# Second layer: order of the squares of q and k, sums of squares of y on ScalarE, and the last low parts behind y's scaling

## The edit

In the attention stage ScalarE's second square is issued right behind VectorE's first sum, and the root right behind the second sum; VectorE takes the first sum ahead of the index keys. TensorE issues three units, not two, ahead of the transposes of q and k, and three, not four, ahead of the first turn of the probabilities. In the state-space stage the squares of y and their sums go from VectorE to ScalarE, one pair late. One high and low part and two products with the gates go from the end of that block into the next block; there, some high and low parts change places with the merging.

```diff
 # attention, ScalarE
                     S.done(act, act.activation(sq2[:], qkv[:, 0, 0:NH * HD], ACT.Square), sm("head_sq"))
-                    take(2)
+                    act.wait_ge(sm("head_sums"), 1)
+                    S.done(act, act.activation(sq2[:], qkv[:, 1, 0:NH * HD], ACT.Square), sm("head_sq"))
+                    take(1)
+                    act.wait_ge(sm("head_sums"), 2)
+                    S.done(act, act.activation(ssum[:], ssum[:], ACT.Sqrt), sm("head_rms"))
+                    take(1)
                     act.wait_ge(sm("i_turned"), 1)
...
-                    act.wait_ge(sm("head_sums"), 1)
-                    S.done(act, act.activation(sq2[:], qkv[:, 1, 0:NH * HD], ACT.Square), sm("head_sq"))
-                    act.wait_ge(sm("head_sums"), 2)
-                    S.done(act, act.activation(ssum[:], ssum[:], ACT.Sqrt), sm("head_rms"))
-                    take(2)
+                    take(3)
                     act.wait_ge(sm("q_turned"), 1)
...
                     exps(1)
-                    take(2)
+                    take(1)
                     turned(1, P0[:, :, 0:P])
 # attention, TensorE
                     mm.then_inc(sm("i_turned"), 1)
-                    give(2)
+                    give(3)
                     pe.wait_ge(sm("i_ready"), 1)
                     pe.wait_ge(sm("q_rotated"), TT)
...
                     scores(1)
-                    give(4)
+                    give(3)
                     pe.wait_ge(sm("i_scored"), 2)
 # attention, VectorE (head_sums(t) is the sum of sq2 and its scaling, as before)
                     V.link(dve, dve.tensor_scalar(wix[:], idt[:, :, 320:324], IH ** -0.5 * ID ** -0.5, None, ALU.mult))
+                    head_sums(0)
                     dve.wait_ge(sm("dev_ready"), 1)
...
-                    for t in range(TT):
-                        dve.wait_ge(sm("head_sq"), t + 1)
...
+                    head_sums(1)
                     dve.wait_ge(sm("head_rms"), 1)
 # state space, ScalarE
+                    def square(i):
+                        c, g = PAIRS[i]
+                        act.wait_ge(sm("zs_used"), i + 1)
+                        S.done(act, act.activation(squares[:], y[:, c, g * GW:(g + 1) * GW], ACT.Square,
+                                                   accum_out=gs[:, c, g:g + 1]), sm("squared"))
...
                             make_high(act, U_ZS + f + 2)
+                            if i and f % 2 == 1:
+                                square(i - 1)
                             fill_made(act, f)
...
                     S.done(act, act.activation(inh[:], azT[:], ACT.Copy), sm("in_high"))
+                    make_high(act, U_ATT + 2)
+                    square(len(PAIRS) - 1)
                     act.wait_ge(sm("gs_ready"), 1)
                     S.done(act, act.activation(gs[:], gs[:], ACT.Sqrt), sm("gs_rms"))
-                    for u in range(U_ATT + 2, U_SSM):
-                        make_high(act, u)
 # state space, VectorE
                         V.done(dve, dve.tensor_tensor(y[:, c, gw], y[:, c, gw], zs[:, c, :], ALU.mult), sm("zs_used"))
-                        V.link(dve, dve.tensor_tensor(t5[:], y[:, c, gw], y[:, c, gw], ALU.mult))
-                        V.link(dve, dve.tensor_reduce(gs[:, c, g:g + 1], t5[:], AX.X, ALU.add))
-                    V.done(dve, dve.tensor_scalar(gs[:], gs[:], 1.0 / GW, EPS, ALU.mult, ALU.add), sm("gs_ready"))
                     dve.wait_ge(sm("in_high"), 2)
                     V.done(dve, dve.tensor_tensor(inl[:], azT[:], inh[:].bitcast(F32), ALU.subtract), sm("in_low"))
+                    dve.wait_ge(sm("squared"), len(PAIRS))
+                    V.done(dve, dve.tensor_scalar(gs[:], gs[:], 1.0 / GW, EPS, ALU.mult, ALU.add), sm("gs_ready"))
...
-                    for u in range(U_ATT + 2, U_SSM):
-                        make_low(dve, u)
-                    for f in range(16, 18):
...
-                        V.done(dve, dve.tensor_tensor(m2, m2, ps[:, 4 + f % 2, :], ALU.mult), sm("att_gated"))
+                    make_low(dve, U_ATT + 2)
 # last block, TensorE
                     turn(range(4))
+                    pe.wait_ge(sm("att_gated"), 2)
                     unit_by_columns(pe, U_ATT + 2, 4, None, (inh, inl))
 # last block, ScalarE (VectorE likewise with make_low, and with gated(16) and gated(17) ahead of the loop)
                     for i in range(8):
+                        if i == 2:
+                            make_high(act, U_ATT + 3)
...
-                        for u in (U_SSM + 2 * m + 4, U_SSM + 2 * m + 5):
-                            if u < U_OUT + 2:
-                                make_high(act, u)
+                        if m < 3:
+                            make_high(act, U_SSM + 2 * m + 4)
                         act.wait_ge(sm("mer_ready"), m + 1)
                         S.done(act, act.activation(tile2(inh, m), tile2(mer, m), ACT.Copy), sm("mh_ready"))
+                        if m < 3:
+                            make_high(act, U_SSM + 2 * m + 5)
```

More of the change, by code:

```diff
@@ L2012, in _, with head_sums @@
                 def _(dve):
+                    def head_sums(t):
+                        dve.wait_ge(sm("head_sq"), t + 1)
+                        V.link(dve, dve.tensor_reduce(ssum[:, t, :], sq2[:].rearrange("p (h d) -> p h d", h=NH), AX.X,
+                                                      ALU.add))
+                        V.done(dve, dve.tensor_scalar(ssum[:, t, :], ssum[:, t, :], 1.0 / HD, EPS, ALU.mult, ALU.add),
+                               sm("head_sums"))
                     for t in range(TT):
@@ L2133, in two_layers @@
             t5 = sb("t5", [P, GW], at=pj)
+            squares = sb("squares", [P, GW], at=pj)
             gs = sb("gs", [P, TT, SG], at=pj)
@@ L2168, in _ @@
                 def _(sp):
-                    for u in range(U_ZS + 2, U_SSM + 3):
+                    for u in range(U_ZS + 2, U_SSM + 2):
                         load_unit(sp, u)
@@ L2367, in _ @@
                 def _(sp):
-                    for u in range(U_SSM + 3, len(UNITS2)):
+                    for u in range(U_SSM + 2, len(UNITS2)):
                         load_unit(sp, u)
@@ L2464, in gated @@
                         V.done(dve, dve.tensor_tensor(m2, m2, ps[:, 4 + f % 2, :], ALU.mult), sm("att_gated"))
+                    gated(16)
+                    gated(17)
                     for i in range(8):
+                        if i == 2:
+                            make_low(dve, U_ATT + 3)
                         if i == 4:
@@ L2481, in _ @@
                             make_low(dve, U_SSM + 3)
-                        for u in (U_SSM + 2 * m + 4, U_SSM + 2 * m + 5):
-                            if u < U_OUT + 2 and m < 3:
-                                make_low(dve, u)
+                        if m < 3:
+                            make_low(dve, U_SSM + 2 * m + 4)
                         dve.wait_ge(sm("u_used"), U_SSM + 2 * m + 2)
@@ L2490, in _ @@
                                sm("ml_ready"))
+                        if m < 3:
+                            make_low(dve, U_SSM + 2 * m + 5)
                     for u in range(U_OUT + 2, U_OUT + 4):
```

## What the kernel has to compute

```python
h = rms_norm(x, norm_g[l]) * (1.0 + scale[:, None, :]) + shift[:, None, :]
proj = h @ w_in[l]
(q, k, v, z_att, q_idx, k_idx, w_idx, z_ssm, xbc, dt_raw, gate_logits) = jnp.split(proj, pts, axis=-1)
q = partial_rope(rms_norm(q.reshape(bsz, s, 8, 128), q_norm_g[l]), cos_a, sin_a)
k = partial_rope(rms_norm(k.reshape(bsz, s, 2, 128), k_norm_g[l]), cos_a, sin_a)
q_idx = partial_rope(q_idx.reshape(bsz, s, 4, 64), cos_i, sin_i) * (64 ** -0.5)
k_idx = partial_rope(layer_norm(k_idx, idx_k_ln_g[l], idx_k_ln_b[l])[:, :, None, :], cos_i, sin_i)[:, :, 0, :]
o_att = sparse_attention(q, k, v, q_idx, k_idx, w_idx) * jax.nn.silu(z_att)   # top 64 keys of each query
y_att = o_att @ w_branch_att[l]
xbc = jax.nn.silu(causal_depthwise_conv_2(xbc, conv_w[l], conv_b[l]))
y = ssd(xs, dt, a, bm, cm) + d_skip[l][:, None] * xs                          # 2 chunks x 4 groups of 8 heads
y = y.reshape(bsz, s, 2048) * jax.nn.silu(z_ssm)
y = rms_norm(y.reshape(bsz, s, 4, 512), ssm_norm_g[l].reshape(4, 512)).reshape(bsz, s, 2048)
y_ssm = y @ w_branch_ssm[l]
merged = jax.nn.sigmoid(g_att) * y_att + jax.nn.sigmoid(g_ssm) * y_ssm
x = x + gate[:, None, :] * (merged @ w_out[l])
```

## Where the time went without the edit

| what | before |
|---|---|
| median of three runs | 1830.21 us |
| the profiled execution's own time, and its span | 1831.8 us, 1830.0 us |
| mean granted TensorE clock | 0.978 |
| TensorE busy | 1727.2 us, 94% |
| VectorE busy | 562.6 us, 31% |
| ScalarE busy | 410.7 us, 22% |
| granted clock, 1460 to 1480 us | 0.74 |
| granted clock, 1480 to 1720 us | 1.00 in every stretch of 20 us |
| granted clock, 1720 to 1740 us | 0.84 |
| TensorE busy, 1480 to 1560 us | 79.95 of 80 us |

### One profiled run, no edit

One profiled execution on the slowest core, in us unless ns is written; L12 is line 12 of the kernel. 1 busy time (PEld: TensorE's weight loads), 2 busy tenths in 40 slices (PEclk: granted clock), 3 DMA queues, 4 the chain that ended last, 5 costly groups with the idle time before them and its releaser, 6 DMA issues. The chain is left out here.

```text
span 1830.0 us, 39634 instructions
## 1 busy us (share of the span) xinstructions
PE 1727.2 (94%) x17283; PEld 1004.4 (55%) x17283; DVE 562.6 (31%) x777; ACT 410.7 (22%) x688; POOL 106.8 (6%) x121
## 2 busy tenths in 40 slices
PE   6999987999999999999999999999958899999898
PEld 4875653344343443434434343343437788898898
DVE  2263163111121111111111111111144646667754
ACT  2244143000000000000000000000014358454442
POOL 0111020000000000000000000000000135110000
PEclk9999999999999999999999999999978999999999
DMA  9976495999999999999999999999755335333462
GB/s 345 352 277 233 146 341 208 362 400 392 401 395 401 395 403 392 403 400 396 401 395 399 404 395 403 392 398 396 278 179 152 116 93 158 119 109 122 127 171 72
DMA packets 187878, 545.45 MB, mean 298 GB/s; under 512 B 16216, under 2 KB 90216, under 8 KB 154952
## 3 DMA queue, kind: packets, MB, share of 16 engines
q1 hardware_dynamic: 172432, 519.49, 75.2%
q10 hardware_dynamic: 10968, 15.40, 2.3%
q0 software_dynamic: 4416, 9.69, 1.6%
HBM read 526.06 MB, written 17.84 MB: 297 GB/s over the span
## 5 line engine op out<-in xcount | busy, mean ns | idle before, releaser
L1430 PE MATMUL ps<-ring_low,xg 128*32 128x512 f32 x3072 | 343.8, 596 | 0.0
L1430 PE MATMUL ps<-first_ring,xg 128*32 128x512 f32 x3072 | 335.4, 592 | 0.0
L1561 DVE TENSOR_SCALAR gl<-ps 128x768 f32<-128x768 f32 x32 | 30.6, 958 | 683.3 <-PE ps L1430 683.3
L1430 PEld LDWEIGHTS ps<-first_ring,xg 128*32 128x32 f32 x3072 | 99.5, 110 | 230.1 <-issue 230.1
L1430 PEld LDWEIGHTS ps<-ring_low,xg 128*32 128x32 f32 x3072 | 96.3, 110 | 205.9 <-issue 200.0
L1453 PE MATMUL ps<-first_ring,aT 128*32 128x256 f32 x3072 | 173.3, 382 | 2.3 <-ACT aT L1512 2.3
L1453 PE MATMUL ps<-raw_more,aT 128*32 128x256 f32 x3072 | 171.6, 379 | 0.0
L1453 PEld LDWEIGHTS ps<-first_ring,aT 128*32 128x32 f32 x3072 | 100.4, 111 | 82.5 <-issue 20.2
L1506 ACT ACTIVATE sg<-gl 128x768 f32<-128x768 f32 x32 | 27.0, 844 | 511.6 <-DVE gl L1561 511.6
L1453 PEld LDWEIGHTS ps<-raw_more,aT 128*32 128x32 f32 x3072 | 99.8, 110 | 65.9
L1511 ACT ACTIVATE aT<-ps 128x576 f32<-128x576 f32 x32 | 20.8, 651 | 443.8 <-PE ps L1441 434.0
(11 more groups left out here) (501 smaller groups left out, 1898.1 us busy)
## 6 DMA issues: line engine op xcount, KB each, us to landing
first_ring<-in_w_up_dram SPq DMA_DIRECT2D x128, 1024.0 KB, 6.9
ring_low<-in_w_up_dram SPq DMA_DIRECT2D x128, 1024.0 KB, 7.0
raw_more<-in_w_down_dram SPq DMA_DIRECT2D x64, 1024.0 KB, 7.5
first_ring<-in_w_down_dram SPq DMA_DIRECT2D x64, 1024.0 KB, 7.0
ring_low<-in_w_in_dram SPq DMA_DIRECT2D x39, 1024.0 KB, 5.4
first_ring<-in_w_ada_dram SPq DMA_DIRECT2D x7, 2048.0 KB, 20.2
ring_low<-in_w_ada_dram SPq DMA_DIRECT2D x5, 2048.0 KB, 16.7
y_dram<-ye ACTq DMA_DIRECT2D x32, 288.0 KB, 5.8
```

Source lines behind the costliest of these rows:

```text
L1430: mm = pe.matmul(ps[32 * q:32 * q + 32, u, :], xg[:, k, 32 * block_of:32 * block_of + 32], w[:, :, 256 * f:256 * f + 256], start=False, st ...
L1561: dve.tensor_scalar(gl[:], ps[:, 0:3, 0:256], LIMIT, None, ALU.min).then_inc(s(tag, "glu_ready"), 1)
```

## A guess before measuring

TensorE was taken to bound the second layer; 9 us (transposes of q and k), 7 (pairs), 3.2 (stage's end) and about 1 (merging) summed to 20 us, so 1810 us, between 1803 and 1820.

## Measured

Run time went down by 1.4%.

| | before | after |
|---|---|---|
| median of four runs each | 1830.64 us | 1804.69 us (1804.35 to 1804.96) |
| ratio, 95% interval | | 0.9857 (0.9845 to 0.9869) |
| span of the profiled execution | 1830.0 us | 1803.2 us |
| mean granted TensorE clock | 0.978 | 0.983 |
| TensorE busy | 1727.2 us | 1717.5 us |

The kernel is 26.0 us (1.4%) faster; 1810 was forecast, between 1803 and 1820.

What follows compares the result with a forecast made beforehand.

Steps and rivals of the forecast that it cites:

- The transposes of q and k: Attention stage: one more unit and an earlier second square close TensorE's 9.26 us gap; about 11 us, counted as 9.
- VectorE's later work takes about 2 us back: Attention stage: top keys, dt and low parts move by only 4 us, TensorE may wait again; 11 us counted as 9.
- The rotation's end: Attention stage, VectorE's rotation of q and k: it ends some 3.5 us sooner.
- The strongest counter-case: Late index keys drop the clock ahead of two whole units, ScalarE's squares hold back fills: 1835 us; slower given 0.03.
- The pairs: State-space stage: square and sum, 1.4 us a pair, leave VectorE against waits of at most 1.1; 7 of 8.1 us.
- The end of the stage: State-space stage's end, TensorE idle 6.47 us: only one low part stays, gs waits behind the input's low part; 3.2 us.
- the clock falls there still: Start of the last block, behind the state-space stage: TensorE's clock still falls; no gain counted for it.
- The merging: Last block, high and low parts changing places with the merging: about 1 us gained.

## Looking back

### Why the prediction was right, and where its sum fell short

**The cause.** 1810 us were forecast, between 1803 and 1820; the kernel went from 1830.6 to 1804.7 us. TensorE bounds the second layer, and the change takes away the places where it stood waiting for VectorE. Of the 26.8 us between the two traces, 10.4 come from the transposes of q and k, 8.7 from the eight pairs of the state-space stage, 3.9 from the end of that stage, 2.8 from the last block, and 1.0 from a stretch that the change does not touch. Parts made alone confirm the first three: the attention part alone took the kernel from 1831.3 to 1820.8 us, the squares of y on ScalarE alone from 1831.2 to 1820.9, and the last low part and the gate products moved alone from 1831.2 to 1827.1.

**The transposes of q and k: 9 us were forecast, 10.4 came.** It was said that one more unit fills most of the 9.3 us in which TensorE stood idle, that an earlier second square brings VectorE's rotation forward, that the transposes then run at full clock, and that VectorE's later work takes about 2 us back. The first three held, though the rotation came further forward than was said. The last was sized too high: the wait that came back, for the low part of a unit, is 1.0 us. So the 10.4 us are 9.3 of stop and 2.2 of clock, less this wait. Each half alone brings most of the part: ScalarE's second square and its root issued early, with nothing else changed, made the kernel 8.3 us faster (7.1 in this stretch of its trace), the extra unit alone 7.5 (6.1). Together they bring 10.6 (10.4), since what they remove is one and the same stop, and each alone leaves 2.7 or 2.4 us of it, with a fall of the clock. In the kernel before, the clock was at half (1.2 GHz) when the transposes ran:

```profile
1466.00:1467.00 1.00, 0.76 (x4) 0.79 (x5) 0.55 (x3) 0.00 (x0) 0.00 (x0) 0.50 0.00 0
```

(a stretch in us, its length, busy time of TensorE's matmuls, its weight loads, VectorE, ScalarE and GpSimd, granted clock, DMA share, GB/s). In the kernel after, the same transposes:

```profile
1462.70:1465.00 2.30, 2.30 (x22) 2.30 (x21) 0.00 (x0) 2.03 (x6) 0.48 (x1) 1.00 0.40 75
```

The rotation's end moved by 6.5 us against TensorE's work, not by the 3.5 us that were forecast. The early square alone already shows this (the rotation ended at 1459.6 in place of 1466.1 us). The start of the rotation's steps moved by 3.5 us; the other 3 us are steps that GpSimd no longer stretches, which the forecast left out: while GpSimd adds the taps of the convolution, a step of VectorE's rotation takes four times as long. In the kernel before, VectorE and GpSimd side by side:

```profile
1452.98 0.33 DVE L1819 TENSOR_TENSOR rt<-qkv,sin 128x160 f32<-128x160 f32 x1
1453.34 3.96 POOL L1842 TENSOR_TENSOR xbc<-xbc,taps 128x512 f32<-128x512 f32 x3 [22.63 <-ACT xbc L1882]
1453.34 1.44 DVE L1820 TENSOR_TENSOR rt<-qkv,cos 128x160 f32<-128x160 f32 x1
```

Six steps were stretched so before, by about 1 us each, and three after, because the first half of the rotation now ends (1450.23 us) before GpSimd starts (1452.30 us). In the whole change these 3 us bring nothing, as TensorE's third unit ends 4 us after the rotation; with the early square alone they are what cut the stop to 2.7 us. The Trainium skill, SBUF — State Buffer, section "SBUF: two separate sides", says that VectorE and GpSimd share one pair of ports, that a VectorE instruction with two inputs in SBUF (such as these steps) and a GpSimd instruction that reads SBUF (such as these additions) contend for it, and that the one which comes first keeps it for its whole instruction. By that rule a step waits for about one addition of GpSimd, by an estimate from the row above 3.96 / 3 = 1.3 us; the trace agrees, with 1.44 us against 0.33.

**The strongest counter-case.** It was that the index keys, now behind the first sum, come too late for TensorE, that the clock falls there, and that ScalarE's squares hold back the fills: 1835 us. The keys came in time, but only 0.2 us ahead of TensorE, so that it was in part luck; what late keys would have cost, no run shows. The fills were not held back: TensorE's waits in the pairs fell.

**The pairs: 7 us were forecast, 8.7 came.** It was said that 1.4 us of squares a pair leave VectorE's list against waits of at most 1.1 us, and that ScalarE has room. Both held, but the bound was read too low: 1.1 us is the longest single wait, and in three pairs TensorE waited twice, for `xd` and for the masked sums, 0.94 and 0.46 us, so 1.4 us in all, as much as a pair's square and sum. TensorE's waits for VectorE fell from 8.1 to 1.2 us, and the squares of y moved alone gave the whole 8.7. The other 1.8 us lie in the time for which TensorE is recorded busy in this stage, 137.6 us before and 135.7 after. Some 0.6 of them are products right behind a wait, which are recorded longer (those of `xd` last 632 ns on average before and 591 after, the masked sums' 319 and 300); the rest stays open. ScalarE pays 0.6 us for each square and 0.2 us for reading out its sum, and TensorE waits for none of it.

**The end of the stage: 3.2 us were forecast, 3.9 came.** It was said that one low part and the gate products leave VectorE's list and that gs, now behind the low part of the input, takes some back. That held. A low part (2.2 us), two products (1.4) and the last square and sum (1.4) left, and VectorE now stands idle 1.7 us for the root of gs, so its list ends 3.3 us sooner. Its last instruction in the kernel before was

```profile
1730.71 1.40 DVE L2354 TENSOR_TENSOR ring_low<-ring_low,ps 128x512 f32<-128x512 f32 x2
```

and from its end TensorE's first transpose was 2.65 us away; in the kernel after it was 2.10. These 0.5 us were not counted, and they are no effect that a run shows: the same passage took 2.1 to 3.3 us over the traces of all eight kernels, and 2.53, 2.76 and 3.01 us in three that change nothing there. The squares of y moved alone gained nothing here (the end came 0.5 us later, by that passage). It is the moved low part that gives the gain, 3.75 us by itself.

**The failed step: "the clock falls there still".** It was said that the clock still falls when the last block begins. In the profiled execution of the kernel after, it stayed at its upper level (2.4 GHz), and 16 transposes and 16 products later TensorE was 2.7 us ahead. The stretch up to the first branch product was 1.5 us shorter, 0.7 us of new waiting included: VectorE's low part of y ended 16.0 us after the block's start in both kernels, and TensorE now came to it sooner.

```profile
1710.70:1718.30 7.60, 7.54 (x65) 7.57 (x66) 6.10 (x9) 6.61 (x10) 0.00 (x0) 1.00 0.91 236
```

In the kernel before, it was at half there:

```profile
1734.70:1738.00 3.30, 3.24 (x16) 3.27 (x17) 0.99 (x3) 1.99 (x5) 0.00 (x0) 0.50 1.19 292
```

This is no safe gain. The three executions without a profile had a mean granted clock of 0.981 or 0.982, not 0.983, and were as fast or up to 0.6 us faster, so the times do not show that each of them had it. Behind almost the same stop (2.73 us with the low part moved alone, 2.92 us with the whole change but the merging in its old order) the clock fell. The Trainium skill, TensorE: Matmul & The Clock Gate, section "What's actually happening", says that the clock has two levels and that the watch over TensorE's activity runs freely, not from a kernel's own start. By that rule the same short stop may or may not cost the clock. The traces fit it, though none isolates it: stops of 2.38, 2.69, 2.73 and 2.92 us were followed by a fall, the one of 2.60 was not.

**The merging: about 1 us was forecast, 1.3 came.** The old order put back into the whole change brought back TensorE's wait of 1.6 us ahead of the last projection. Its trace is 2.1 us longer, 1.3 of them behind the first branch product and 0.7 from a longer stop and a fallen clock at the last block's start.

So every part came out larger than it was counted: 1.4, 1.7, 0.7 and 0.3 us over, 1.5 for the last block's start, where the clock stayed up, and 1.0 from a stretch that the change leaves alone. Of these, the 1.0, the 1.5 and 0.5 of the 0.7 are scatter or no safe gain. The time lies in the range, near its lower end.

### What to carry to other kernels

When one engine bounds a stage and its stops wait for another engine's list, count what leaves that list between the awaited result and the one before it: 1.4 us of squares a pair were worth 8.7 us over the seven pairs ahead of the stage's last two units, most of their weight, since TensorE had waited up to 1.4 us in a pair and ScalarE had time. Filling a stop with other work and shortening the chain behind it are two remedies for the same stop; each alone brought over half of the part (7.1 and 6.1 of 10.4 us), and only both together left none and kept the clock. Work pushed out of the end of a block, 3.6 us here, pays if its engine has time for it early in the next block: moved alone, it took 4.1 us off the kernel.

### What the runs showed of the hardware

- A stop of TensorE of 2.38 us was enough for the clock to go from 2.4 to 1.2 GHz just behind it, so that 20 transposes took 3.49 us, not 2.35; behind a stop of 2.60 us, in another kernel and place, it stayed up.
- GpSimd's additions stretch VectorE's steps beside them by about 1 us each: 1.27 to 1.44 us for steps of 0.33 us, and up to 3.39 us for a low part of 2.29 us. A chain on VectorE that ends ahead of GpSimd's start gains this on top of what it was moved by.
- From VectorE's last instruction of the state-space block to TensorE's first of the next it took 2.1 to 3.3 us over the traces of eight kernels, and 2.53, 2.65, 2.76 and 3.01 us in four in which that stage is the same.
